# The token tiles of a mixture-of-experts gather: plain eviction and strided weight reads instead of strided eviction and plain weight reads

## The edit

The evictions now copy each PSUM bank straight, 512 neighbouring elements to 512 neighbouring elements, so `hth` and `htl` hold the features in their natural order. The gather reads its 128 weight columns from them with a step of 8 elements (32 bytes). The same is done in `windows`, the path for the case that an expert gets more tokens than a pair's tile holds. Counts of instructions, their order and their waits stay as they are.

```diff
-        def tokens_k(v, j):
-
-            q = P // 2 * (j % 2)
-            return v[:, j // 2, :].rearrange("p (k q) -> p k q", k=KD)[:, :, q:q + P // 2]
-
-        def tokens_ps(j):
-            return ps[:, j, :].rearrange("p (q k) -> p k q", k=KD)
...
@@ pick
-                        src = (hth, htl)[part][:, hf, k * P:(k + 1) * P]
+                        src = (hth, htl)[part][:, hf, :].rearrange("p (q k) -> p k q", k=KD)[:, k, :]
                         last = mm(dst, src, epick[:, half % 2, hf, :], start=(part == 0 and hf == 0 and k % 2 == 0),
                                   stop=(part == 1 and hf == TH - 1), skip_group_check=True)
...
@@ windows
-                                last = mm(ps[:, k % 4, :], src[:, hf, k * P:(k + 1) * P],
+                                last = mm(ps[:, k % 4, :], src[:, hf, :].rearrange("p (q k) -> p k q", k=KD)[:, k, :],
                                           gsel_r[:, w, hf, :], start=(hf == 0 and part == 0),
                                           stop=(hf == TH - 1 and part == 1))
...
@@ ScalarE
-                    act_(tokens_k(hth, j), tokens_ps(j), ACT.Identity).then_inc(S.hth, 1)
+                    act_(hth[:, j // 2, wide_cols(j % 2)], ps[:, j, :], ACT.Identity).then_inc(S.hth, 1)
...
@@ VectorE
-                    v_.tensor_tensor(tokens_k(htl, j), tokens_ps(j), tokens_k(hth, j).bitcast(F32), ALU.subtract
-                                     ).then_inc(S.htl, 1)
+                    v_.tensor_tensor(htl[:, j // 2, wide_cols(j % 2)], ps[:, j, :],
+                                     hth[:, j // 2, wide_cols(j % 2)].bitcast(F32), ALU.subtract).then_inc(S.htl, 1)
```

## The computation

```python
def hierarchical_moe(h, w_rg, b_rg, w_re, b_re, w_g, w_u, w_d):
    b, s, d = h.shape
    t = h.reshape(b * s, d)
    ...
    combine = jnp.sum(jax.nn.one_hot(expert_id, N_EXPERTS, dtype=jnp.float32) * weights[..., None],
                      axis=1).astype(h.dtype)
    out = jnp.zeros_like(t)
    for gi in range(N_EXPERT_GROUPS):
        sl = slice(gi * EXPERTS_PER_GROUP, (gi + 1) * EXPERTS_PER_GROUP)
        act = jax.nn.silu(jnp.einsum("td,edh->teh", t, w_g[sl])) * jnp.einsum("td,edh->teh", t, w_u[sl])
        out = out + jnp.einsum("teh,ehd->td", act * combine[:, sl, None], w_d[sl])
    return out.reshape(b, s, d)
```

## Baseline

| | |
|---|---|
| median of three runs | 2039.31 us (2038.57 to 2039.89) |
| profiled execution, its time | 2039.89 us |
| profiled execution, its span | 2038.1 us |
| TensorE matmuls busy | 1934.5 us (95%) |
| TensorE weight loads busy | 1559.7 us (77%) |
| VectorE busy | 1290.9 us (63%) |
| ScalarE busy | 727.0 us (36%) |
| DMA | 547.03 MB, mean 268 GB/s |

### One profiled run, no edit

One profiled execution on the slowest core, in us unless ns is written; L12 is line 12 of the kernel. 1 busy time (PEld: TensorE's weight loads), 2 busy tenths in 40 slices (PEclk: granted clock), 3 DMA queues, 4 the chain that ended last, 5 costly groups with the idle time before them and its releaser, 6 DMA issues.

```text
span 2038.1 us, 30480 instructions
## 1 busy us (share of the span) xinstructions
PE 1934.5 (95%) x12003; PEld 1559.7 (77%) x12003; DVE 1290.9 (63%) x2022; ACT 727.0 (36%) x1230; POOL 70.4 (3%) x111
## 2 busy tenths in 40 slices
PE   4989899998999899998999999999999999999998
PEld 3878645554888645555999888899989898888997
DVE  6898423344999423435788757666667887576555
ACT  2012222222021222223434456544464336555444
POOL 0101000000011000000000002000000000110000
PEclk6999799999999799999999999999999999999999
DMA  8939789996949799998599942667637995516651
GB/s 314 377 111 330 310 364 411 412 409 236 352 143 330 291 403 412 408 414 313 198 330 351 282 124 84 224 230 267 217 125 285 322 350 157 145 63 214 201 186 41
DMA packets 266961, 547.03 MB, mean 268 GB/s; under 512 B 31042, under 2 KB 187212, under 8 KB 242252
## 3 DMA queue, kind: packets, MB, share of 16 engines
q1 hardware_dynamic: 266828, 545.19, 74.0%
HBM read 544.08 MB, written 4.22 MB: 269 GB/s over the span
## 4 chain that ended last, share of the span: by engine, by line
PE 73%; DVE 15%; issue 4%; ACT 4%; SPq 2%; DMA 1%; POOL 0%; DVEq 0%; POOLq 0%; ACTq 0%
PE ps L837 11%; PE ps L703 10%; PE ps L761 10%; PE ps L734 6%; PE ps L922 6%; PE ps L736 6%; PE ps L735 6%; DVE acc L2020 5%; PE ps L789 3%; DVE arena L2138 3%; DVE wsp L2059 3%; PE ps L906 2%; PE ps L720 2%; SPq L438 1%; ACT wsp L1570 1%
## 5 line engine op out<-in xcount | busy, mean ns | idle before, releaser
L2059 DVE TENSOR_TENSOR wsp<-ring,wsp 128x1024 fp32r<-128x1024 f32 x264 | 321.7, 1224 | 186.3 <-ACT wsp L1570 178.9
L734 PE MATMUL ps<-hsp,wsp 128*128 128x256 f32 x1408 | 401.1, 285 | 5.8 <-DVE hsp L2536 3.1
L735 PE MATMUL ps<-hsp,wsp 128*128 128x256 f32 x1408 | 398.4, 283 | 0.0
L736 PE MATMUL ps<-hsp,wsp 128*128 128x256 f32 x1408 | 398.3, 283 | 0.0
L1570 ACT ACTIVATE wsp<-ring 128x1024 fp32r<-128x1024 f32 x264 | 278.2, 1057 | 334.6 <-PE ps L736 245.2
L703 PE MATMUL ps<-arena,ring 128*128 128x256 f32 x1280 | 285.3, 384 | 4.2 <-PE ps L703 2.7
L734 PEld LDWEIGHTS ps<-hsp,wsp 128*128 128x128 f32 x1408 | 270.0, 192 | 8.9 <-DVE wsp L2059 4.5
L703 PEld LDWEIGHTS ps<-arena,ring 128*128 128x128 f32 x1280 | 244.6, 192 | 40.1 <-issue 5.0
L735 PEld LDWEIGHTS ps<-hsp,wsp 128*128 128x128 f32 x1408 | 270.2, 192 | 0.7
L736 PEld LDWEIGHTS ps<-hsp,wsp 128*128 128x128 f32 x1408 | 270.1, 192 | 0.0
L761 PE MATMUL ps<-wsp,asp 128*128 128x512 f32 x1056 | 254.9, 394 | 1.7 <-DVE wsp L2059 0.2
(11 more groups left out here) (254 smaller groups left out, 2473.1 us busy)
## 6 DMA issues: line engine op xcount, KB each, us to landing
ring<-in_w_expert_gate_dram SPq DMA_DIRECT2D x64, 1024.0 KB, 9.0
ring<-in_w_expert_up_dram SPq DMA_DIRECT2D x64, 1024.0 KB, 11.0
ring<-in_w_expert_down_dram SPq DMA_DIRECT2D x64, 1024.0 KB, 10.5
ring<-in_ada_w_dram SPq DMA_DIRECT2D x48, 1152.0 KB, 9.5
ring<-in_ffn_w_gate_dram SPq DMA_DIRECT2D x44, 1024.0 KB, 11.6
ring<-in_ffn_w_up_dram SPq DMA_DIRECT2D x44, 1024.0 KB, 13.8
ring<-in_ffn_w_down_dram SPq DMA_DIRECT2D x44, 1024.0 KB, 5.3
ring<-in_w_ada_dram SPq DMA_DIRECT2D x32, 1152.0 KB, 11.2
```

The source lines that it names most:

```text
L734: mm(dst, hi, v_hi, start=start, stop=False, skip_group_check=True)
L735: mm(dst, hi, v_lo, start=False, stop=False, skip_group_check=True)
L736: return mm(dst, lo, v_hi, start=False, stop=stop, skip_group_check=True)
L2059: v_.tensor_tensor(split_part(at % SPLITS, 1, n), piece(unit, n), split_part(at % SPLITS, 0, n, F32), ALU.subtract).then_inc(S.wlo, 1)
```

## Expected

The prediction took TensorE to bound the expert stages. It counted 0 for the evictions and some 60 ns x 512 = 31 us for the stepped weight loads: 2039 + 31 = 2070 us, range 2037 to 2108.

## Measured

The kernel now needs 2.7% more time.

The kernel after the change takes 2095.99 us (2092.07 to 2100.37, four runs) against 2038.94 us before: 1.0274 times as long, with an interval of 1.0256 to 1.0293, or some 57 us more. The profiled execution took 2098.92 us, its span is 2097.2 us. Lines moved by 8: L781 after is L789 before, L829 is L837, L914 is L922, L1712 is L1720, L2223 is L2231.

A forecast was written before the change was run, and what follows sets the result against it.

The forecast's parts named there:

- TensorE as the bound: Expert stages: the chain of waits runs unbroken through TensorE, so whatever lengthens a gather matmul goes straight into the end.
- Nothing from the evictions: 16 evictions, 10.2 us in all, lose their step of 8 elements; nothing showed it cost them anything, so 0 counted.
- The price of the step: 512 gather weight loads of 189 ns: 67 ns more each, some 60 ns of it showing, 31 us in all.
- a transpose whose stationary operand is read with a step of 2: Transpose of `act_e`: its load takes 206 ns against 139 for the packed transpose of `epick`; source of the 67 ns.
- nearly all of the longer load would show: Gather: load and the matmul before it are already about even, so some 60 of 67 ns show per load.
- The case of twice the price: Gather weight loads: if the step costs per element in both halves of an fp32r load, about 2100 us.
- The way to the other side: Gather weight loads: fp32r already takes elements slowly enough for the step to cost nothing, staying hidden; 2039 us, chance 0.33.

## Looking back

### Why the direction was right and the size short

**What set the outcome.** The change makes 512 weight loads of the gather read fp32r elements 32 bytes apart. Each then takes 338 ns instead of 189, and a gather matmul starts every 243 ns instead of every 118. TensorE sets the time of the expert stages and has no slack there, so a pair of experts takes 17.1 us instead of 15.3, and the kernel 2096 us instead of 2039. With the reads packed again and all else as after the change (the experts then get the features in another order, with the same amount of work) it took 2040.7 us, 1.0001 times the time before (0.9992 to 1.0011); with the step in half of the loads 2066.2 us. That shows the step in the loads as the whole cause, within some 2 us.

**TensorE as the bound: right.** The prediction held that what lengthens a gather matmul goes straight into the end. The chain of waits runs through TensorE after the change too, and it is busy for 154.00 of 154.00 us in the regular pairs. The two blocks of 8 gather matmuls of a pair grew by 1.98 us (2.04 + 1.94 against 1.06 + 0.94) and the pair by 1.80. The other 0.18 us is a pause in the scatter that the kernel before had and that the longer gather covers.

**Nothing from the evictions: right.** The prediction counted 0 for taking the step of 8 elements out of them. ScalarE's took 598 ns before and 597 after, VectorE's 674 and 675. For an eviction of 512 elements the step in PSUM had cost nothing.

**The price of the step: wrong by half, and from a row that did not measure it.** The prediction took 67 ns a load, because a transpose whose stationary operand is read with a step of 2 had a load of 206 ns where a packed one had 139, and let 60 ns of it show: 31 us and 2070. The load grew by 149 ns and the spacing by 125. That nearly all of the longer load would show was right (125 of 149 ns); the price itself was less than half of what was measured. And the step of 2 is not what makes that transpose's load longer, at least not in this form: with a step of 2 in the gather itself the load took 196 ns, 7 more than packed, and the kernel 2039.2 us. What costs those 67 ns stays open, so it was in part luck that a price from this row pointed the right way. The case of twice the price, named with about 2100 us, came near the time, but its reason (a cost per element in both halves of an fp32r load) does not go with a step of 2 that added only 7 ns to the load of as many elements.

**What the price goes by.** Steps of 1, 2, 4 and 8 elements gave loads of 189, 196, 329 and 338 ns, and 2039.9, 2039.2, 2093.7 and 2096.0 us. The jump lies between 8 and 16 bytes. The Trainium skill ("Advanced Engine Details and Errata", SBUF Cachelines) states that lines have 16 bytes in SBUF, and that at least two hits on a line are needed to absorb the latency of the memory. By that rule a step of 2, with two elements to a line, is free, and a step of 4, with one, costs as much as one of 8. The runs agree at the step of 2 (7 ns in the load, 2039.2 us) and nearly at 4 against 8 (329 against 338 ns, 2093.7 against 2096.0 us). The Trainium skill ("SBUF — State Buffer", Door 1: The DMA port swizzle) puts the distance that can be stepped for free at 4 fp32. The run with a step of 4, 54 us slower, differs, and the measurement decides.

**The way to the other side.** The prediction's strongest rival, with a chance of 0.33 for the same time, was that the fp32r load stays hidden in spite of its step, at 2039 us. That happened at a step of 2 elements (2039.2 us), not at 8.

**Where the 59 us between the profiled executions lie.** The regular pairs of the two layers, twelve each, gave 43.3 us. From the first gather to the third pair the layers lost 14.7 us (6.94 and 7.76), and 5.2 of that is the clock, which the prediction did not have: granted at its half level for about three microseconds at a time around the end of gather matmuls, it stretched four blocks of other matmuls from 21.2 to 26.4 us. The rest, some 1 us, is gains and losses outside the expert stages.

### What to carry to other kernels

Where TensorE sets the time, a bad reading order in a weight load is paid with every matmul, here 125 ns each; an eviction that reorders is paid once per tile, and here it was free. Lay out a stationary fp32r operand in SBUF so that neighbouring elements of a load, if not packed, are at most 8 bytes apart; a layout in pairs of neighbours was as fast as the packed one. Take the price of an access pattern from an instruction of the same kind and type: the nearest row with a step, of another operation, misled in both directions.

### What was not expected of the hardware

The stepped load does not follow TensorE's clock. The first gather of the kernel after runs at the half level; a window of it, and its loads in the timeline (start us, length us, what):

```profile
238.70:242.50 3.80, 3.80 (x16) 0.50 1.00 398
```

```profile
238.66 3.92 PEld L781 LDWEIGHTS ps<-epick,hth 128*128 128x128 f32 x16 [0.41 <-issue]
```

With one load of 338 ns at the end, 16 loads in 3.92 us start every 239 ns ((3.92 - 0.338) / 15), at a granted clock of 0.50, as against 243 ns at 1.00. The packed loads of the kernel before do follow the clock: 330 ns in their first gather, at 0.50, against 189 at 1.00, with matmuls starting every 211 ns against 118. So the pace of a stepped load was set by something other than TensorE's clock; that this is the read from SBUF fits the jump between steps of 2 and 4, but no run measured it by itself.

The order in which an eviction walks through the same elements can matter where a step alone does not. VectorE's eviction of the low tile took 674 ns with PSUM read in steps of 8 elements and runs of 64 written, and 1050 ns with PSUM read in order and single elements written 512 bytes apart.
